# A gated scan's key factor: folded in before the exponentials, or multiplied in after them on GpSimd

**Profiler page.** How to read it: one execution, slowest core, us unless ns; L and a number is a source line. 1 busy time by engine, 2 the same in 40 slices (tenths; PEclk the granted TensorE clock), 3 DMA queues, 4 the chain that set the end, 5 groups by cost and what they waited for, 6 DMA issues and landing times.

```text
span 3452.2 us, 37294 instructions
## 1 busy us (share of the span) xinstructions
PE 3140.3 (91%) x14560; PEld 2444.7 (71%) x14560; DVE 1852.3 (54%) x2608; ACT 1254.1 (36%) x1995; POOL 335.5 (10%) x261
## 2 busy tenths in 40 slices
PE   6898899998898899998998797999889887979997
PEld 4576688886576688885666766888656467668886
DVE  6565544457665544457665546444667644464445
ACT  4544322234544322344444333222333423332222
POOL 2000200013000100012001202000110012020001
PEclk9898999999998999999999999999999989999998
DMA  3110233222110233331112312223211123123322
GB/s 119 43 50 25 74 98 97 94 96 79 43 50 27 77 96 97 98 98 61 54 50 74 110 49 68 97 98 98 74 55 55 37 66 111 44 72 96 95 97 79
DMA packets 72650, 259.07 MB, mean 75 GB/s; under 512 B 7908, under 2 KB 10088, under 8 KB 71976
## 3 DMA queue, kind: packets, MB, share of 16 engines
q1 hardware_dynamic: 71672, 252.73, 22.8%
q0 software_dynamic: 816, 4.13, 0.4%
HBM read 254.73 MB, written 2.10 MB: 74 GB/s over the span
## 4 chain that ended last, share of the span: by engine, by line
PE 55%; issue 29%; DVE 8%; POOLq 3%; ACT 3%; DVEq 2%; POOL 1%; DMA 0%; ACTq 0%; SPq 0%
PE bank L485 40%; POOLq L2489 3%; DVE w_lo L1725 2%; PE bank L968 2%; PE bank L979 1%; PE bank L694 1%; ACT w_hi L1135 1%; PE bank L546 1%; PE bank L989 1%; PE bank L534 1%; PE bank L1005 1%; PE bank L993 1%; PE bank L733 1%; PE bank L512 1%; PE bank L721 1%
## 5 line engine op out<-in xcount | busy, mean ns | idle before, releaser
L485 PE MATMUL bank<-a_hi,w_hi 128*128 128x512 f32 x2040 | 831.3, 408 | 111.0 <-DVE a_lo L1755 47.6
L485 PE MATMUL bank<-a_lo,w_hi 128*128 128x512 f32 x2040 | 804.8, 395 | 0.0
L485 PE MATMUL bank<-a_hi,w_lo 128*128 128x512 f32 x2040 | 804.3, 394 | 0.0
L1725 DVE TENSOR_TENSOR w_lo<-w_raw,w_hi 128x1024 fp32r<-128x1024 f32 (+1 forms) x474 | 621.4, 1312 | 334.3 <-ACT w_hi L1135 332.7
L485 PE MATMUL bank<-b_hi,w_hi 128*128 128x512 f32 (+1 forms) x1688 | 651.3, 386 | 74.2 <-DVE w_lo L1725 38.5
L1135 ACT ACTIVATE w_hi<-w_raw 128x1024 fp32r<-128x1024 f32 (+1 forms) x474 | 493.7, 1043 | 414.2 <-DMA w_raw<-weights 414.2
L485 PE MATMUL bank<-b_lo,w_hi 128*128 128x512 f32 (+1 forms) x1688 | 641.8, 380 | 0.0
L485 PE MATMUL bank<-b_hi,w_lo 128*128 128x512 f32 (+1 forms) x1688 | 640.7, 380 | 0.0
L485 PEld LDWEIGHTS bank<-a_hi,w_hi 128*128 128x128 f32 x2040 | 389.8, 191 | 225.4 <-issue 78.4
L485 PEld LDWEIGHTS bank<-a_lo,w_hi 128*128 128x128 f32 x2040 | 390.5, 191 | 85.8 <-issue 7.9
L485 PEld LDWEIGHTS bank<-a_hi,w_lo 128*128 128x128 f32 x2040 | 389.4, 191 | 84.5
(11 more groups left out here) (274 smaller groups left out, 2998.6 us busy)
## 6 DMA issues: line engine op xcount, KB each, us to landing
w_raw<-weights SPq DMA_DIRECT2D x458, 512.0 KB, 3.4
w_raw<-weights SPq DMA_DIRECT2D x16, 384.0 KB, 3.0
x<-x SPq DMA_DIRECT2D x1, 2048.0 KB, 9.4
mem<-mem POOLq DMA_DIRECT2D x2, 1024.0 KB, 5.3
out<-x SPq DMA_DIRECT2D x8, 256.0 KB, 2.0
mem<-mem SPq DMA_DIRECT2D x1, 1024.0 KB, 14.9
ple<-ple POOLq DMA_DIRECT2D x2, 512.0 KB, 3.8
pos_i<-positions POOLq DMA_DIRECT2D x2, 256.0 KB, 6.7
```

The lines of the kernel that those rows point to most:

```text
L485: last = mm(bank[G_BANK[u % 4] if at is None else at][:, 0:cols], w[:, u % SLOTS, ks], t[:, k, 0:cols], start=(k == 0 and n == 0), stop=(k ...
L1725: tt(w_lo[:, u % SLOTS, w], w_raw[:, u % SLOTS, w], f32(w_hi[:, u % SLOTS, w]), ALU.subtract).then_inc(w_lo_ready, 1)
```

**Old kernel.**

- median of three executions: 3451.58 us (3450.99 to 3454.02)
- the profiled execution's own time: 3454.02 us
- its span in the profile: 3452.2 us
- TensorE matmul busy: 3140.3 us, 91%
- VectorE busy: 1852.3 us, 54%
- ScalarE busy: 1254.1 us, 36%
- GpSimd busy: 335.5 us, 10%
- chain that ended last: PE 55%, issue 29%, DVE 8%
- the nine levels' scores, layer 0, from level 0 to level 8: 154.4 to 236.5 us
- one VectorE eviction at line 1889 in that stretch: 0.69 us
- granted TensorE clock, 160 to 180 us and 180 to 220 us: 0.83 and 1.00

**Reference program.**

```python
log_f = jnp.logaddexp(jnp.log(lb), jnp.log1p(-lb) + jax.nn.log_sigmoid(fp))
key = (1.0 - lb) * jax.nn.sigmoid(-fp)
qf = jax.nn.silu(q)
...
G = jnp.cumsum(lf, axis=2)
inter = einsum('bhld,bhde->bhle', q_ * exp(G), S_state)
decay = exp(where(causal, G_l - G_s, -inf))
A = einsum('bhld,bhlsd,bhsd->bhls', q_, decay, k_)
o = inter + einsum('bhls,bhse->bhle', A, v_)
```

**Change tried.** The suffix sums start at zero instead of the log of the key: GpSimd clears `h_ls` (a new semaphore `h_started`), and one Ln over 128x1024 goes. After every level's exponentials GpSimd multiplies `h_k` by `h_key` (128x1024, nine times a layer), and TensorE's scores wait for that product. In VectorE's queue the widening of the sums moves from ahead of the level's query product to behind it, and `memory_end(1)` moves from behind level 1's work to just behind level 0's. In ScalarE's queue the exponentials of a level come later: before, those of level n+1 stood ahead of `finish(12+n)`, now they stand behind it; the transposed value tiles are copied between level 0's and level 1's exponentials, and the other Ln moves behind `exps(7)`.

```diff
@@ TensorE
                 def level_scores(lev):
                     if lev < 9:
-                        pe.wait_ge(h_exp_made, 9 * l + lev + 1)
                         pe.wait_ge(h_ops_made, 9 * l + lev + 1)
+                        pe.wait_ge(h_key_made, 9 * l + lev + 1)
@@ ScalarE
                 exps(4)
-                act.wait_ge(h_f_made, l + 1)
-                f(h_lp, h_lp, ACT.Ln)
-                f(h_ls[l][:, :, :], h_key, ACT.Ln)
                 finish(10)
                 exps(5)
                 ahead(first + 13)
-                act.drain()
-                level_exps(0)
                 finish(11)
                 exps(6)
                 ahead(first + 14)
+                finish(12)
                 exps(7)
-                finish(12)
                 ahead(first + 15)
-                level_exps(1)
+                act.wait_ge(h_f_made, l + 1)
+                f(h_lp, h_lp, ACT.Ln)
                 denominators(1)
+                act.drain()
+                act.wait_ge(h_started, l + 1)
+                level_exps(0)
                 value_tile(2, 6)
                 value_tile(3, 7)
+                level_exps(1)
+                finish(13)
                 ahead(first + 16)
+                act.wait_ge(m_ended, 2 * (l + 1))
+                squares(G_SQ_O, [o[:, 0, :], o[:, 1, :]])
                 level_exps(2)
-                finish(13)
+                finish(14)
                 ahead(first + 17)
                 level_exps(3)
-                finish(14)
-                act.wait_ge(m_ended, 2 * (l + 1))
-                squares(G_SQ_O, [o[:, 0, :], o[:, 1, :]])
+                finish(15)
+                roots(0, 40, 16)
                 ahead(first + 18)
                 level_exps(4)
-                finish(15)
-                roots(0, 40, 16)
+                finish(16)
                 ahead(first + 19)
                 level_exps(5)
-                finish(16)
+                finish(17)
                 ahead(first + 20)
                 level_exps(6)
-                finish(17)
-                ahead(first + 21)
-                level_exps(7)
                 value_tile(4, 7)
                 finish(18)
                 act.drain()
                 squares(G_SQ_QK, [y[:, t, :] for t in (T_SQ, T_SQ + 1, T_SQ + 2, T_SQ + 3, T_SK)])
+                ahead(first + 21)
+                level_exps(7)
+                roots(1, 0, 40)
                 ahead(first + 22)
                 level_exps(8)
-                roots(1, 0, 40)
                 level_take(7)
@@ VectorE
-                        ts(h_key[:, t, :], h_key[:, t, :], one_lb[:, k:k + 1], 2.0 ** -63, ALU.mult, ALU.max)
+                        ts(h_key[:, t, :], h_key[:, t, :], one_lb[:, k:k + 1], None, ALU.mult)
...
-                def level_scan(lev):
-                    dve.wait_ge(h_exp_made, 9 * l + lev + 1)
-                    w = 2 ** lev
...
                 def level_queries(lev):
                     dve.wait_ge(h_exp_made, 9 * l + lev + 1)
...
                     q_ = h_q[l][:, lev % 2, :, :]
                     tt(q_, q_, y[:, T_HQ:T_HQ + 2, :], ALU.mult).then_inc(h_ops_made, 1)
+                    if lev < 8:
+                        w = 2 ** lev
+                        pre = h_lp.rearrange("p t (b c w) -> p (t b) c w", c=2, w=w)
+                        suf = h_ls[l][:, :, :].rearrange("p t (b c w) -> p (t b) c w", c=2, w=w)
+                        whole = lambda side: pre[:, :, side, w - 1:w].broadcast_to([P, S // w, w])
+                        tt(suf[:, :, 0, :], suf[:, :, 0, :], whole(1), ALU.add)
+                        dve.drain()
+                        tt(pre[:, :, 1, :], pre[:, :, 1, :], whole(0), ALU.add)
+                        dve.drain().then_inc(h_scan_made, 1)
...
                 evict(11)
                 ahead(first + 14)
-                level_scan(0)
                 block(6)
-                block(7)
                 evict(12)
                 ahead(first + 15)
+                block(7)
                 level_queries(0)
+                memory_end(1)
                 for lev in range(1, 9):
-                    if lev < 8:
-                        level_scan(lev)
                     level_queries(lev)
                     if lev < 8:
                         level_take(lev - 1)
-                    if lev == 1:
-                        memory_end(1)
                     evict(12 + lev)
                     ahead(first + 15 + lev)
@@ GpSimd
+                pool.wait_ge(h_f_made, l + 1)
+                pool.memset(h_ls[l][:, :, :], 0.0).then_inc(h_started, 1)
                 pool.wait_ge(m_summed, 16 * (l + 1))
                 pool.memset(h_d[l][:, :, :, :], 0.0).then_inc(h_zeroed, 1)
+                for lev in range(9):
+                    pool.wait_ge(h_exp_made, 9 * l + lev + 1)
+                    k = h_k[l][:, lev % 2, :, :]
+                    pool.tensor_tensor(k, k, h_key, ALU.mult).then_inc(h_key_made, 1)
```

More of the change, by code:

```diff
@@ L338, in build @@
             sem("m_scored"), sem("m_w_made"), sem("m_s_made"), sem("m_summed"), sem("m_den_made"), sem("m_ended"))
-        h_f_made, h_zeroed, h_exp_made, h_ops_made, h_scan_made, h_scored, h_taken, h_took, h_summed = (
-            sem("h_f_made"), sem("h_zeroed"), sem("h_exp_made"), sem("h_ops_made"),
+        h_f_made, h_started, h_zeroed, h_exp_made, h_ops_made, h_key_made, h_scan_made, h_scored, h_taken, h_took, h_summed = (
+            sem("h_f_made"), sem("h_started"), sem("h_zeroed"), sem("h_exp_made"), sem("h_ops_made"), sem("h_key_made"),
             sem("h_scan_made"), sem("h_scored"), sem("h_taken"), sem("h_took"), sem("h_summed"))
```

**Forecast.** TensorE was taken to bound the stretch. 7 to 8 us more from level 1 to level 8, plus a later start (level 1 about 176 instead of 167.0), made about 16.5 us a layer, 33 for two: 3484 us, range 3470 to 3500.

**Outcome.** Run time went up by 1.9%.

The changed kernel takes 3516.75 us, median of four executions (3513.90 to 3522.11), against 3451.28 us for the kernel before: a ratio of 1.0188, interval 1.0175 to 1.0201, or 65.5 us slower.

The account below looks back on a forecast made before the run.

Parts of the forecast that it names:

- The ring: Levels 1 to 8: product and widening 2.7 us, copies 2.6, eviction 0.7, ScalarE's finish, split and exponentials 3.7; 9.7 us a turn.
- The 4 us for roots and squares: Up to level 6: roots with two table loads, and squares, add about 4 us to seven turns of 68 us.
- the last 3 us of the 75: Level 1 to level 8: 75 us estimated, from 68, about 4, and level 7's long norm sums, unsized, staying with TensorE.
- The step that failed: VectorE's part of each level: query product and widening together put at 2.7 us (196.05 to 198.76 in the earlier trace).
- The start up to level 1: Ahead of level 1: later exponentials, product and mLSTM block put level 1's scores at about 176 us instead of 167.0.
- The late mLSTM block: Ahead of level 1: the mLSTM's last block waits for a finish and a weight split, about 4 us.
- the wait ahead of level 1's scores: Behind the transposes: TensorE waits for level 1's exponentials and GpSimd's product, some 5 us, where it waited for nothing.
- The product as a wait of TensorE: Ahead of level 0's scores: GpSimd's product adds 2 x 1.28 = 2.6 us.
- The way to the other side: Levels hide under TensorE's 67.5 us, the start catches up, the 5.7 us mLSTM wait goes: about 3439 us; faster 0.05.
- The clock: TensorE's idle gaps may also cost granted clock; no size of its own, included only in the range.

**Why the prediction had the direction right and the size wrong.**

The forecast was slower by 33 us, to 3484 us, with 3500 us as the upper end. The changed kernel is slower by 65.5 us. The main cause is a pair: the queues' new order made each level a ring between ScalarE and VectorE (with that order alone, and no product, the kernel took 3488.61 us, 38.5 us over before), and GpSimd's product holds up a VectorE sum inside that ring (with memsets of about the same length in the product's place the changed kernel took 3488.10 us instead of 3516.75, so 28.6 us).

- **The ring: right, and close in size for what it counted.** It was said that ScalarE's later exponentials close a ring from VectorE's query product, widening, copies and eviction to ScalarE's finish, split and exponentials and back, 9.7 us a turn, and that TensorE would need 75 us from level 1 to level 8 instead of 67.5. With the order alone a turn took 9.46 us and the stretch 76.5 us. The 4 us for roots and squares came true too: in the changed kernel the turn with the roots took 14.61 us and that with the squares 12.69, against 11.67 for a plain one. These terms add up to 72 us; the last 3 us of the 75 had no row of their own.
- **The step that failed: the durations in the ring were taken from a trace in which GpSimd was idle.** The widening was put in at 2.7 us together with the query product, and the GpSimd product only as a wait of TensorE. In the changed kernel the sum into the suffix sums took 2.86 us on average instead of 0.68 us, since it and GpSimd's product exclude each other; a turn took 11.67 us (192.93 to 204.60 on ScalarE), and the stretch 88.1 us in layer 0 and 87.4 in layer 1, some 13 more than forecast in each. That is the larger part of the 32.8 us that the forecast was short.
- **The start up to level 1: near in size, partly for the wrong reason.** Level 1's scores were put at 176 us and began at 178.6; before they began at 167.0. The late mLSTM block cost a wait of 4.35 us, as foreseen (about 4). But the wait ahead of level 1's scores, put at some 5 us for exponentials and product, was 9.01 us, and its releaser was the masked copy of level 0's scores, which VectorE's queue holds behind level 1's query product and widening. The product had ended by then (175.59 against 178.57), and so had the memsets in the kernel that had them in its place (175.44 against 176.60). With the order alone level 1 began at 174.2 us and the wait was 6.87 us; the other 4.4 us read in the trace as two hold-ups of 2.15 us, one ahead of the mLSTM's end and one ahead of the copies.
- **The product as a wait of TensorE: wrong as a price.** It was put at 2.6 us ahead of the scores. With three memsets of 3.10 us in the product's place, for which TensorE waits in the same way, the kernel took 3488.10 us against 3488.61 for the order alone: at level 0 TensorE waited 2.8 us instead of 0.9, but then 2.1 us less for the mLSTM's end, and from level 1 on the copies came last. Level 0's scores themselves took 3.48 us instead of 2.06 there, so in the trace some 1.2 us a layer were lost up to level 1, too little to show in the medians.
- **The way to the other side did not come about.** It was that the ring hides under TensorE's own work, and that the 5.7 us wait for the mLSTM's end goes. That wait did go, to 0.4 us, but in layer 0 the ring was longer than TensorE's work in levels 2, 3, 4 and 6, where TensorE waited for it (0.5 to 5.6 us).
- **The clock** was left to the range, and it did go down: 0.85 of 2.4 GHz against 0.94 in the levels, with the scores at 3.2 to 3.8 us instead of 2.06 behind each gap of 3 us or more. From level 1 to level 8 of layer 0 TensorE waited 12.6 us for the copies, and the same matmuls kept it busy for 75.4 us instead of 67.5. So of the 20.6 us that this stretch grew by, 7.9 are matmuls that ran longer; how much of that would have been waiting at the higher clock, no run measured.

How the hold-up reads in the rows: both engines are released by the same exponential. VectorE's query product starts at 196.53 us and GpSimd's product at 196.57; the first takes its usual 1.23 us, the second 3.44 instead of 2.40, about the query product's length more, so it was held up by the query product first. VectorE's next two-input sum starts at 197.67 and ends at 200.56, half a microsecond behind the product's end at 200.01. The Trainium skill says this of the pair on its page "SBUF — State Buffer", section "Who interferes with whom": a VectorE instruction with two SBUF inputs contends with a GpSimd instruction that reads SBUF, but not with one that only writes it. The page's section "Summary: rules for kernel authors" adds that the one that issues second fully blocks until the first is through. The traces agree: the blocked sum took 2.86 us, the memsets left it at 0.685 us, and the masked copies, of whose two inputs only the mask is in SBUF, took 2.60 us beside a product of 2.40.

Why the same product cost only 5.0 us when it was added to the kernel before in its old order (3455.09 us): there the exponentials of a level were often done while VectorE was still at the copies of an earlier one, so that four of layer 0's nine products ran beside those. The sixteen sums into the suffix sums took 15.3 us in all, against 45.7 in the changed kernel and 11.0 with memsets, and behind level 1 of layer 0 TensorE waited for VectorE's copies only 0.3 us. With the changed kernel's exponentials of levels 2 to 6 moved a tile earlier and all else kept, the time fell by 41.1 us to 3475.70; the product then held up the weight split in those levels (2.13 us instead of 1.23 in one of them), the sixteen sums took 23.8 us in all, and TensorE waited 0.4 us for VectorE's copies behind level 1 instead of 12.6.

What stays open: the 23.8 us that this last kernel is still over before were not taken apart by a run. Its trace has level 1's scores at 180.18 us, 13.2 us late, with the mLSTM block's wait of 4.36 us and the copies' wait of 9.03 us in it as in the changed kernel. In layer 1 level 1's scores start 23.7 us late against 14.9 us at level 8 of layer 0, so at least 8.8 us were lost there too. What makes up the 11.6 us at the start of the changed kernel is likewise read from the traces, not from an experiment on the start alone. Nor was VectorE's new order run without ScalarE's: the 38.5 us are those of both.

**What to carry to other kernels.**

Before work goes to an engine that looks free, ask beside which instructions of its neighbour it will run: the neighbour's durations in the old trace hold only while the other engine is silent. Ask too whether the change takes away a lead: an operation put behind a handover instead of ahead of it can turn two queues with slack into a ring, and where that ring is the longest chain, what is added in it comes out in the kernel's time. Here the order alone cost 38.5 us and the product alone 5.0, and both together 65.5, because the order decided where the hold-up fell.

**What the runs showed of the hardware that was not expected.**

A two-input sum of 128x512 float32 on VectorE took 2.83 to 2.89 us instead of 0.68 us when it started during a two-input product of 128x1024 on GpSimd, and the product itself took 3.4 us instead of 2.4 when it started just behind a two-input operation of VectorE. Beside masked copies out of PSUM (2.60 us, with the product at 2.40) neither lost anything, and three memsets of 128x1024 on GpSimd (3.10 us) left the sum at 0.685 us.
